# Two opening blocks of a hybrid decoder step joined into one, with its latent projections in split fp32r products

## The chip, the core and the metric

The kernel runs as one program on one core of a Trainium2 chip. The metric is the device time of one execution in microseconds (us), the median of several runs.

## The reference, cut to what matters

The reference computes one layer of a decoder with three branches (latent attention, a gated linear recurrence, cross-attention), for 1024 prompt tokens and 64 sample tokens. The change touches only its start: the normalised input, its first 672 projected columns, and the prompt's memory keys and values.

```python
def rmsnorm(x, g):
    xf = x.astype(jnp.float32)
    y = xf * lax.rsqrt(jnp.mean(xf * xf, axis=-1, keepdims=True) + EPS)
    return (y * g.astype(jnp.float32)).astype(x.dtype)

def memory_kv(mem, g_mem, w_mem_kv):
    kv = jnp.einsum('bmd,de->bme', rmsnorm(mem, g_mem), w_mem_kv)
    ...
def mixer_layer(x, pos, ...):
    h = rmsnorm(x, g_norm)
    z = jnp.einsum('btd,de->bte', h, w_in)
    (cq, ckv_raw, kr, z_a, ...) = jnp.split(z, np.cumsum(SPLITS)[:-1], axis=-1)
    q = jnp.einsum('btr,rhe->bthe', rmsnorm(cq, g_q), w_uq)
    ckv = rmsnorm(ckv_raw, g_kv)
    k_pe = rope(kr, pos)
    ...
```

The first 672 columns of z are 384 of cq (query features), 256 of ckv_raw (latents) and 32 of kr (the rotary key). All values are float32.

## The kernel before, in words

The program is a row of blocks. In a block each engine (TensorE as PE, VectorE as DVE, ScalarE as ACT, GpSimd as POOL, and SyncE as SP, which issues most DMAs) works through its own list in order and waits on semaphores. Between two blocks all engines meet at a barrier, which the trace shows as a branch.

**Block 1** (lines 168 to 292) makes the normalised input with features on the partitions. Eleven token tiles are loaded: eight of the prompt, one of 64 sample tokens, two of the memory tokens. For each, ACT sums the squares (L230) and takes a root (L223), DVE inverts it and scales the tile (L249, L250), PE turns the tile in eight 128x128 transposes (L290), and DVE takes it out of PSUM with a gain (L260), into `hT` (or `hmT` for the memory). SP loads the tokens, then four slabs of weights: two of `w_mem`, and the 672 columns of `w_in` in two pieces.

**Block 2** (lines 296 to 560) has three things in it. First, PE projects `hT` on the 672 columns in six chunks (three of cq, two of ckv, one of kr), each over all 1088 tokens in three spans of 384, 384 and 320 (L509), as plain float32 matmuls. Second, beside it, DVE and ACT split `hT` for later blocks into a high part (rounded to fp32r, a float32 form with fewer bits that PE takes in one pass) and a low part (what is left). They do it chunk by chunk through two staging buffers (L350, L459, L419), and SP writes both parts to DRAM (L390, L392). Two slabs of gate weights are split the same way (L466, L397, L399). Third, PE sums the squares over the features (L520), makes the memory keys and values (L530, 32 float32 matmuls of 512 columns, in two halves), swaps the rotary key (L538), turns the memory keys (L545), and turns the nine latent tiles (L558, L559). DVE normalises cq and ckv between them (L471, the reciprocal L475, the products L477), rotates the key (L484 to L489), and empties PSUM (L491, L495).

**Block 3** is the prompt's attention, whose first PE line is L879. At its start SP brings the low parts back from DRAM into the place of `hT` (L697), for block 4, which makes the gates as split products: high times high, high times low and low times high, all fp32r, added in PSUM (L1061). POOL makes the low part of its weights (L1028). These lines of block 4 are used below as the trace's example of the operations that the change brings into the first block.

Of the kernel before, what the change touches and what calls it, by code (L numbers as in the profile page):

```python
# [66 lines left out]
def build(nc, x_prompt, x_sample, mem_prompt, lat_pool, rope_pool, page_table, state_in, mem_k, mem_v,  # L67
# [4 lines left out]
    with ctx:  # L72
# [4 lines left out]
        def rounded(name, at, chunks, n):  # L77


            assert at % 8 == 0  # L80
            with ExitStack() as placed:
                if at:
                    placed.enter_context(nc.sbuf_tensor(name + "_before", [128, at], F32))
                v = placed.enter_context(nc.sbuf_tensor(name, [128, chunks * n], F32R))
                return v[:, :].rearrange("p (a b) -> p a b", b=n)
# [76 lines left out]
        xt = work.take(11, D)  # L162
        junk = work.take(D)
        pages = work.take(NB * PAGES).bitcast(I32)
        lane = work.take(1)
# [5 lines left out]
        s_slab = [sem(f"slab_loaded{i}") for i in range(4)]  # L171
        w_cols = w_in[0].rearrange("(c p) n -> p c n", p=128)
        m_cols = w_mem[0].rearrange("(c p) n -> p c n", p=128)
        slabs = [m_cols[:, :, 0:512], m_cols[:, :, 512:1024], w_cols[:, :, 0:512], w_cols[:, :, 512:C_ZA]]
        into = Arena(gate_at, gate_end)
        slab = [into.take(DC, 512) for _ in range(3)] + [Arena(WORDS - DC * (C_ZA - 512), WORDS).take(DC, C_ZA - 512)]
# [6 lines left out]
        s_ev = sem("turned_evacuated")  # L183
        s_v1 = sem("vector_chain1")
        tiles = [(x_prompt[0, 128 * i:128 * i + 128, :], 128, hT, 128 * i, gn) for i in range(TILES)]
        tiles += [(x_sample.rearrange("b t d -> (b t) d"), TN, hT, TP, gn)]
        tiles += [(mem_prompt[0, 128 * i:128 * i + 128, :], 128, hmT, 128 * i, gm) for i in range(2)]
        with nc.Block() as block:
            @block.sync
            def _(sp):  # L190
                sp.dma_start(ident, c_ident).then_inc(s_ident, 16)
                for i, (src, rows, _, _, _) in enumerate(tiles):
                    sp.dma_start(xt[0:rows, i, :], src).then_inc(s_x[i], 16)

                for n, src in enumerate(slabs):
                    sp.dma_start(slab[n], src).then_inc(s_slab[n], 16)

            @block.gpsimd
            def _(pool):
# [3 lines left out]
                with nc.allow_non_contiguous_dma(reason="gains, a few words per partition"):  # L203
                    pool.dma_start(gq, g_q.rearrange("a (c p) -> p (a c)", p=128)).then_inc(s_const, 16)
                    pool.dma_start(gkv, g_kv.rearrange("a (c p) -> p (a c)", p=128)).then_inc(s_const, 16)
                    for half in range(2):
                        pool.dma_start(gho[64 * half:64 * half + 64, :], g_ho.rearrange("a v -> v a"))\
                            .then_inc(s_const, 16)
                pool.wait_ge(s_const, 16 * CONSTS)

            @block.scalar
            def _(act):
# [7 lines left out]
                def root(i):  # L220
                    rows = tiles[i][1]
                    act.wait_ge(s_ms, i + 1)
                    nc.scalar.activation(small[0:rows, 32 + i:33 + i], small[0:rows, 16 + i:17 + i], ACT.Sqrt)\  # L223
                        .then_inc(s_rt, 1)
                for i in range(11):
                    rows = tiles[i][1]
                    act.wait_ge(s_x[i], 16)
                    if i:
                        act.wait_ge(s_sq, i)
                    nc.scalar.activation(junk[0:rows, :], xt[0:rows, i, :], ACT.Square,  # L230
                                         accum_out=small[0:rows, i:i + 1]).then_inc(s_sq, 1)
                    if i:
                        root(i - 1)
                root(10)

            @block.vector
            def _(dve):
# [8 lines left out]
                def scale(i):  # L246
# [3 lines left out]
                    nc.vector.tensor_scalar(xt[0:rows, i, :], xt[0:rows, i, :], small[0:rows, 48 + i:49 + i],  # L250
                                            None, ALU.mult).then_inc(s_xn, 1)

                def evacuate(i):
                    _, rows, dst, at, g = tiles[i]
                    for half in range(2):
                        dve.wait_ge(s_tr, 2 * i + half + 1)
                        b = (2 * i + half) % 8
                        src = bank(b).rearrange("p (c t) -> p c t", c=4)[:, :, 0:rows]
                        gain = g[:, 4 * half:4 * half + 4].unsqueeze(2).to_broadcast([128, 4, rows])
                        nc.vector.tensor_tensor(dst[:, 4 * half:4 * half + 4, at:at + rows], src, gain,  # L260
                                                ALU.mult).then_inc(s_ev, 1)
                mean(0)
                for i in range(11):
                    if i + 1 < 11:
                        mean(i + 1)
                    scale(i)
                    if i == 1:
                        dve.wait_ge(s_gain, 32)
                    if i:
                        evacuate(i - 1)  # L270
                evacuate(10)
# [7 lines left out]
            @block.tensor  # L279
            def _(pe):  # L280
                pe.wait_ge(s_ident, 16)
                for i in range(11):
                    rows = tiles[i][1]
                    pe.wait_ge(s_xn, i + 1)
                    for half in range(2):
                        b = (2 * i + half) % 8
                        if 2 * i + half >= 8:
                            pe.wait_ge(s_ev, 2 * i + half - 7)
                        for c in range(4):
                            mm = nc.tensor.transpose(bank(b, at=128 * c, n=rows),  # L290
                                                     xt[0:rows, i, 128 * (4 * half + c):128 * (4 * half + c) + 128],
                                                     ident[0:rows, 0:rows])
                        mm.then_inc(s_tr, 1)

        work = Arena(after_hm, WORDS)
        mvNat = work.take(2, BW)
        mkT = work.take(HC, M)
        after_mem = work.at  # L300
        cqT = work.take(3, T)
        ckvT = work.take(2, T)
        kT = work.take(T)
        rotc = work.take(ROPE)
        cosT = work.take(T)
        sinT = work.take(T)
        after_attn_in = work.at
        sq = [work.take(T) for _ in range(2)]
        rstd = [work.take(T) for _ in range(2)]
        mkNat = work.take(2, BW)  # L310
        krT = work.take(T)
        natural = [work.take(KVL + ROPE) for _ in range(6)]
        over = Arena(after_attn_in, after_attn_in + T)
        natural += [over.take(KVL + ROPE) for _ in range(3)]
        after_prob = after_attn_in + TILES * BW + 4 * 1024
        assert work.at <= after_prob
# [15 lines left out]
        s_v2 = sem("vector_chain2")  # L332
        s_st = sem("latents_stored")
        s_mst = sem("memory_stored")
        chunk_dst = [(cqT[:, 0, :], 2, 0), (cqT[:, 1, :], 2, 128), (cqT[:, 2, :], 2, 256),
                     (ckvT[:, 0, :], 2, 384), (ckvT[:, 1, :], 3, 0), (krT[64:96, :], 3, 128)]
        norms = [(cqT, 3, QL, gq), (ckvT, 2, KVL, gkv)]

        ahead = Arena(after_prob, WORDS)
        wq_pair = ahead.take(3, 2 * (QK + ROPE))  # L340
        wk_pair = ahead.take(2, 2, NOPE)
        wv = ahead.take(2, BW)
        after_ahead = ahead.at
        w_uq_v = w_uq[0].rearrange("(c p) h e -> h p c e", p=128)
        w_uk_v = w_uk[0].rearrange("(c p) h e -> h p c e", p=128)
        s_w = [sem(f"head_weights_loaded{i}") for i in range(2)]
        s_wv3 = sem("value_weights_loaded3")

        def masked(high, x):
# [6 lines left out]
        lD = nc.dram_tensor("h_low_in_dram", [128, DC, T], F32, kind="Internal").ap()  # L356
        high_stage_at = [after_ahead, after_ahead + T]
        low_stage_at = [after_ahead + 2 * T, after_attn_in + 3 * T]
        assert after_ahead + 3 * T <= WORDS - DC * (C_ZA - 512) and all(at % 8 == 0 for at in high_stage_at + low_stage_at)
# [2687 lines left out]
```

## Time and profile before

| | us |
|---|---|
| median of 3 runs (1915.92 to 1918.45) | 1917.43 |
| the profiled execution | 1918.52 |
| its span, first to last instruction | 1916.7 |
| PE busy in it | 1826.4 |
| block 1 (to the first projection) | 37.64 |
| block 2, to the first matmul of block 3 at 173.51 | 135.87 |

A time in the profile is counted from the start of the span. "PE busy" is time with a matmul in flight; "PEld" is the load of a matmul's stationary operand, which runs beside the matmul before it. A wait is listed with what released it: `PE ps L290 <- DVE sb L250` is PE at line 290 waiting for the DVE instruction of line 250. PEclk is the clock that TensorE was granted, 1.00 for 2.4 GHz and 0.50 for 1.2 GHz.

### The profile page before, as it was taken

Reading aid. Unit: us, or ns where it says so; the run is one execution under the profiler, and the core shown is the slowest. Engines: PE = TensorE matmul, PEld = TensorE weight load, DVE = VectorE, ACT = ScalarE, POOL = GpSimd, SP = SyncE. Lnnn points to the kernel's source line nnn. Section 1 sums busy time; section 2 is a strip of 40 time slices with the busy share of each in tenths; the row PEclk is TensorE's granted clock in tenths of the full one; section 3 lists DMA queues with packets and bytes.
Section 4 is the critical chain, followed back from the end, with each engine's and each line's share of the span. In section 5 each row is a group of like instructions: output and inputs, shape, how many; then the busy total and the mean of one; then the engine's idle time right before and its main releaser. Section 6 shows DMA issues by size and latency. Waiting matters only on the chain. (4 is left out here: it accounts for less than half of the span.)

```text
span 1916.7 us, 31869 instructions
## 1 busy us (share of the span) xinstructions
PE 1826.4 (95%) x13615; PEld 1501.4 (78%) x13615; DVE 819.2 (43%) x1540; ACT 596.3 (31%) x1174; POOL 438.1 (23%) x355
## 2 busy tenths in 40 slices
PE   5999999999999889999899999999989999999998
PEld 4654556669998456666678999999889999999986
DVE  5318476650101444445414555555451116651433
ACT  3221344341112433323213443444432223322311
POOL 0000000002221145544019200000034544445200
PEclk8999999999999999999999999999999999999999
DMA  9503100111113356744025522231143334433322
GB/s 300 224 33 112 63 12 12 69 59 44 44 45 109 131 189 215 281 148 148 17 70 145 138 55 66 60 76 42 25 135 83 84 98 147 120 85 83 110 77 88
DMA packets 197671, 193.81 MB, mean 101 GB/s; under 512 B 51644, under 2 KB 159740, under 8 KB 197404
## 3 DMA queue, kind: packets, MB, share of 16 engines
q1 hardware_dynamic: 174284, 138.32, 23.9%
q0 software_dynamic: 20592, 52.63, 9.0%
q8 instruction: 108, 1.77, 0.4%
q10 hardware_dynamic: 2656, 0.84, 0.2%
q14 instruction: 31, 0.25, 0.0%
HBM read 165.02 MB, written 34.02 MB: 104 GB/s over the span
## 5 line engine op out<-in xcount | busy, mean ns | idle before, releaser
L350 DVE TENSOR_SCALAR sb<-sb 128x1024 int32<-128x1024 int32 (+4 forms) x145 | 103.7, 721 | 384.0 <-DMA sb<-in_w_in 152.3
L2795 POOL TENSOR_TENSOR weights_low<-sb 128x1536 fp32r<-128x1536 f32 x42 | 148.1, 3526 | 175.4 <-DVE sb L350 175.4
L1028 POOL TENSOR_TENSOR gate_weights_low<-sb 128x1024 fp32r<-128x1024 f32 x14 | 37.3, 2661 | 540.3 <-DVE sb L350 540.3
L2918 PE MATMUL ps<-h_high_again,weights_high 128*128 128x272 f32 x688 | 142.2, 288 | 2.0 <-ACT weights_high L2834 2.0
L2918 PE MATMUL ps<-h_low,weights_high 128*128 128x272 f32 x688 | 142.3, 288 | 0.0
L2918 PE MATMUL ps<-h_high_again,weights_low 128*128 128x272 f32 x688 | 142.3, 288 | 0.0
L2918 PEld LDWEIGHTS ps<-h_high_again,weights_high 128*128 128x128 f32 x688 | 108.3, 188 | 2.2 <-ACT weights_high L2834 2.2
L2918 PEld LDWEIGHTS ps<-h_high_again,weights_low 128*128 128x128 f32 x688 | 108.4, 188 | 0.0
L2918 PEld LDWEIGHTS ps<-h_low,weights_high 128*128 128x128 f32 x688 | 108.3, 188 | 0.0
L2262 PE MATMUL ps<-h_high_again,recurrence_weights_high 128*128 128x384 f32 (+1 forms) x432 | 105.4, 353 | 2.5 <-PEq L1782 1.2
L2834 ACT CAST weights_high<-sb 128x1536 fp32r<-128x1536 f32 (+1 forms) x44 | 64.2, 1460 | 106.4 <-POOL weights_low L2795 103.0
L2262 PE MATMUL ps<-h_high_again,recurrence_weights_low 128*128 128x384 f32 (+1 forms) x432 | 96.4, 332 | 0.0
L2262 PE MATMUL ps<-h_low,recurrence_weights_high 128*128 128x384 f32 (+1 forms) x432 | 96.3, 331 | 0.0
L1134 POOL DMA_INDIRECT sb<-in_cache_kv_latent,sb x64 | 60.8, 950 | 145.6 <-PE ps L1693 74.0
L509 PE MATMUL ps<-sb 128*128 128x384 f32 (+3 forms) x288 | 89.8, 475 | 2.5 <-DMA sb<-in_w_in 2.5
L913 PE MATMUL ps<-sb 96*128 96x512 f32 (+3 forms) x192 | 76.2, 506 | 8.8 <-ACT sb L745 8.1
L1061 PE MATMUL ps<-h_high,gate_weights_low 128*128 128x384 f32 (+1 forms) x384 | 84.3, 328 | 0.0
L509 PEld LDWEIGHTS ps<-sb 128*128 128x128 f32 (+1 forms) x288 | 51.5, 180 | 40.6 <-issue 11.0
L2262 PEld LDWEIGHTS ps<-h_high_again,recurrence_weights_high 128*128 128x128 f32 x432 | 71.4, 190 | 13.7 <-issue 7.9
L2806 POOL TENSOR_TENSOR sb<-sb 128x544 f32<-128x544 f32 x32 | 44.6, 1395 | 159.0 <-DVE sb L2693 158.7
L1061 PE MATMUL ps<-h_high,gate_weights_high 128*128 128x384 f32 x360 | 79.0, 327 | 0.7 <-PEq L684 0.7
L1061 PE MATMUL ps<-h_low,gate_weights_high 128*128 128x384 f32 x360 | 79.5, 329 | 0.0
(352 smaller groups left out, 3938.8 us busy)
## 6 DMA issues: line engine op xcount, KB each, us to landing
sb<-in_w_in SPq DMA_DIRECT2D x82, 512.0 KB, 4.2
sb<-in_w_branch SPq DMA_DIRECT2D x48, 256.0 KB, 4.5
sb<-in_x_prompt SPq DMA_DIRECT2D x16, 512.0 KB, 4.9
values_by_level<-values POOLq DMA_DIRECT2D x56, 128.0 KB, 4.1
sb<-values_by_level POOLq DMA_DIRECT2D x7, 896.0 KB, 7.6
out<-sb SPq DMA_DIRECT2D x10, 512.0 KB, 2.8
h_low_in_dram<-h_low_staged SPq DMA_DIRECT2D x8, 544.0 KB, 3.2
h_high_in_dram<-h_high_staged SPq DMA_DIRECT2D x8, 544.0 KB, 4.0
```

The source lines that it names most:

```text
L350: return nc.vector.tensor_scalar(high.bitcast(I32), x.bitcast(I32), -4096, None, ALU.bitwise_and)
L509: mm = nc.tensor.matmul(bank(4 * (n % 2) + k, cols, 0, tn, r0), slab[sl][:, c, col:col + cols], hT[:, c, t0:t0 + tn], start=c == 0, stop=c ...
L913: mm = nc.tensor.matmul(bank(slot + b, n=cols), q[0:QK, 128 * j:128 * j + 128], k[0:QK, 512 * b:512 * b + cols], start=True, stop=diag >= 512)
L1028: nc.gpsimd.tensor_tensor(flat(zLowR[n % 3]), flat(zLow[n % 3]), flat(zHigh[n % 3]), ALU.subtract)\
L1061: mm = nc.tensor.matmul(bank(4 * (n % 2) + s, n=tn), w[:, c, :], x[:, t0:t0 + tn], start=c == 0 and part == 0, stop=c == DC - 1 and part == 2)
L1134: pool.indirect_dma_start(out=lat[slot][:, a, :], out_offset=None, in_=lat_rows, in_offset=bass.IndirectOffsetOnAxis(ap=rows, axis=0)).the ...
L2262: mm = nc.tensor.matmul(bank(s, n=tn), w[a][:, c, :], x[c][:, t0:t0 + tn], start=c == 0 and term8 == 0, stop=c == DC - 1 and term8 == 2)
L2795: nc.gpsimd.tensor_tensor(flat(wLowR[slot]), flat(wLow[slot]), flat(wHigh[slot]), ALU.subtract)\
L2806: nc.gpsimd.tensor_tensor(y, y, term[:, i - 1, :], ALU.add).then_inc(s_ba, 1)
L2834: nc.scalar.copy(flat(wHighR[slot][:, c0:DC + 4]), flat(wHigh[slot][:, c0:DC + 4])).then_inc(s_wh, 1)
L2918: mm = nc.tensor.matmul(bank(4 * (k % 2) + s, n=HS2), w[:, c, :], x[:, t0:t0 + HS2], start=c == 0 and part == 0, stop=c == DC - 1 and part ...
```

## The change

The two blocks become one. Its parts are:

- **Loading.** Tokens go through four slots instead of eleven, so a later tile waits until an earlier one has left its slot (SP waits on `tile_turned`). The 672 columns of `w_in` come as three pieces of 160, 256 and 256 columns between the first tokens. The second half of the memory weights is loaded after the last projection.
- **Splitting.** DVE takes a turned tile out of PSUM into one of two buffers of 128 tokens; ACT rounds it into `hFirst` (high); POOL subtracts (low, `hLow`). `hLow` stays on the chip, in the place where `hT` was and where block 4 reads it. The high part goes to DRAM in three DMAs. The weights are rounded by ACT and subtracted by DVE.
- **Projecting.** 18 units (three token spans by six chunks), each of 24 fp32r matmuls: three products of eight. PE turns three tiles, then alternates: a unit, a tile's turn, until all eleven are turned; then the units that are left.
- **The rest.** The latents' sums of squares come right after the projections, then the first memory half, then the sums of cq. DVE normalises cq after the rotary key instead of before.

The diff, cut to the loops that set the order on each engine:

```diff
-            @block.tensor
-            def _(pe):
-                for n, (_, sl, col) in enumerate(chunk_dst):
...
-                    for k, (t0, tn) in enumerate(TOKEN_SPANS):
                         for c in range(DC):
-                            mm = nc.tensor.matmul(bank(4 * (n % 2) + k, cols, 0, tn, r0),
-                                                  slab[sl][:, c, col:col + cols], hT[:, c, t0:t0 + tn],
-                                                  start=c == 0, stop=c == DC - 1)
+                def project(u):
+                    s, n = u // len(CHUNKS), u % len(CHUNKS)
+                    _, _, _, piece, high, low = CHUNKS[n]
+                    t0, tn = TOKEN_SPANS[s]
+                    if n == 0:
+                        pe.wait_ge(s_hl, 3 * s + 3)
+                    if s == 0:
+                        pe.wait_ge(s_wd, piece + 1)
+                    if u >= 6:
+                        pe.wait_ge(s_c_ev, u - 5)
+                    for part, (w, x) in enumerate(((high, hFirst), (high, hLow), (low, hFirst))):
+                        for c in range(DC):
+                            mm = nc.tensor.matmul(bank(u % 6, n=tn), w[:, c, :], x[:, c, t0:t0 + tn],
+                                                  start=part == 0 and c == 0, stop=part == 2 and c == DC - 1)
                     mm.then_inc(s_c, 1)
+                for i in range(AHEAD1):
+                    turn(i)
+                for u in range(PROJECTIONS):
+                    project(u)
+                    if AHEAD1 + u < 11:
+                        turn(AHEAD1 + u)
...
+                pe.wait_ge(s_c_ev, KV_DONE)
+                feature_sums(1, 0)
+                pe.wait_ge(s_ev, 22)
                 memory(0)
+                pe.wait_ge(s_c_ev, PROJECTIONS)
+                feature_sums(0, 2)
...
+            @block.gpsimd
+                for i in range(TILES + 1):
+                    rows = tiles[i][1]
+                    pool.wait_ge(s_hh, i + 1)
+                    nc.gpsimd.tensor_tensor(hLow[:, :, 128 * i:128 * i + rows], raws[i % 2][:, :, 0:rows],
+                                            hFirst[:, :, 128 * i:128 * i + rows].bitcast(F32), ALU.subtract).then_inc(s_hl, 1)
...
+            @block.scalar
+                def tile_high(i):
+                    rows = tiles[i][1]
+                    act.wait_ge(s_ev, 2 * i + 2)
+                    nc.scalar.copy(hFirst[:, :, 128 * i:128 * i + rows], raws[i % 2][:, :, 0:rows]).then_inc(s_hh, 1)
...
+                weights_high(0)
+                for i in range(AHEAD1):
+                    tile_high(i)
+                tile_square(3)
+                tile_root(3)
+                weights_high(1)
+                weights_high(2)
+                for u in range(PROJECTIONS):
+                    if 4 + u < 11:
+                        tile_square(4 + u)
+                        tile_root(4 + u)
+                    chunk_out(u)
+                    if AHEAD1 + u <= TILES:
+                        tile_high(AHEAD1 + u)
...
+            @block.vector
+                def evacuate(i):
+                    if 2 <= i <= TILES:
+                        dve.wait_ge(s_hl, i - 1)
...
+                evacuate(0)
+                scale(2)
+                evacuate(1)
+                weights_low(0)
+                evacuate(2)
...
             @block.sync
-                for c in range(DC):
-                    sp.dma_start(hLowR[c].bitcast(F32), lD[:, c, :]).then_inc(s_hr, 16)
```

On PE, the list before has all eleven turns (L290), the barrier, and then the projections (L509), six chunks of three spans; here the end of the turns and the first chunk, in rows as `order` prints them, with the semaphores waited for:

```order
L290 MATMUL ps<-sb 128x128 [waits turned_evacuated]
L290 MATMUL ps<-sb 128x128 x3
L188 UNCONDITIONAL_BRANCH
L499 UNCONDITIONAL_BRANCH [waits barrier_Pool_Activation_PE_DVE_SP_release]
L509 MATMUL ps<-sb 128x384 [waits slab_loaded2]
L509 MATMUL ps<-sb 128x384 x15
L509 MATMUL ps<-sb 128x320 x8
```

The first projection waits for the barrier and for its slab of weights.

In the changed kernel PE's list (L589 a turn, L606 a unit) goes on after three turns, at their third:

```order
L589 MATMUL ps<-sb 128x128 [waits turned_evacuated,tokens_scaled]
L589 MATMUL ps<-sb 128x128 x3
L589 MATMUL ps<-sb 128x128 [waits turned_evacuated]
L589 MATMUL ps<-sb 128x128 x3
L606 MATMUL ps<-h_high_first,latent_weights_high_rest 128x384 [waits latent_weights_split,h_split]
L606 MATMUL ps<-h_high_first,latent_weights_high_rest 128x384 x7
L606 MATMUL ps<-h_low,latent_weights_high_rest 128x384 x8
L606 MATMUL ps<-h_high_first,latent_weights_low_rest 128x384 x8
L589 MATMUL ps<-sb 128x128 [waits turned_evacuated,tokens_scaled]
```

The first projection stands after three turns instead of eleven, and waits for the low parts of three tiles (`h_split`, by POOL) and of the first weight piece (by DVE).

On DVE, between the features' means and the memory keys, there stood before (L475 a reciprocal, L477 its products, L484 to L489 the rotary key, L491 the memory keys):

```order
L475 RECIPROCAL sb<-sb 128x1088 [waits root_over_features]
L477 SCALAR_TENSOR_TENSOR sb<-sb 128x1088 [waits vector_chain2]
L477 SCALAR_TENSOR_TENSOR sb<-sb 128x1088 x2
L484 TENSOR_TENSOR sb<-ps,sb 32x768 [waits rotary_tables_loaded,rotary_key_swapped,latents_normalised]
L484 TENSOR_TENSOR sb<-ps,sb 32x320
L486 TENSOR_TENSOR sb<-sb 32x1088 [waits vector_chain2]
L487 TENSOR_TENSOR sb<-sb 32x1088 [waits vector_chain2]
L488 COPY sb<-sb 128x128 [waits vector_chain2]
L489 COPY sb<-sb 32x64 [waits vector_chain2]
L491 COPY sb<-ps 128x1024 [waits memory_key_turned]
```

In the changed kernel (L545 the mean of cq, L564 to L569 the rotary key, L551 and L553 the reciprocal and products of cq):

```order
L545 TENSOR_SCALAR sb<-ps 128x768 [waits squares_over_partitions,latents_normalised]
L545 TENSOR_SCALAR sb<-ps 128x320
L564 TENSOR_TENSOR sb<-ps,sb 32x768 [waits rotary_tables_loaded,rotary_key_swapped]
L564 TENSOR_TENSOR sb<-ps,sb 32x320
L566 TENSOR_TENSOR sb<-sb 32x1088 [waits vector_chain1]
L567 TENSOR_TENSOR sb<-sb 32x1088 [waits vector_chain1]
L568 COPY sb<-sb 128x128 [waits vector_chain1]
L569 COPY sb<-sb 32x64 [waits vector_chain1]
L551 RECIPROCAL sb<-sb 128x1088 [waits root_over_features]
L553 SCALAR_TENSOR_TENSOR sb<-sb 128x1088 [waits vector_chain1]
L553 SCALAR_TENSOR_TENSOR sb<-sb 128x1088 x2
L572 COPY sb<-ps 128x1024 [waits memory_key_turned]
```

The reciprocal and the three products of cq moved behind the rotary key, right ahead of the copy of the memory keys.

## Rows read from the trace of the kernel before

**Rows 1.** The page: busy us, share of the span, instructions by engine

```profile
PE 1826.4 (95%) x13615; PEld 1501.4 (78%) x13615; DVE 819.2 (43%) x1540; ACT 596.3 (31%) x1174; POOL 438.1 (23%) x355
```

**Rows 2.** Busy time of each engine in chosen stretches; the first line names the columns

```profile
core 0: us, PE busy (x) PEld busy (x) DVE busy (x) ACT busy (x) POOL busy (x), PEclk, DMA share, GB/s
0.00:11.30 11.30, 0.00 (x0) 0.00 (x0) 1.24 (x5) 6.15 (x10) 4.56 (x11) 1.00 0.84 254
11.30:26.00 14.70, 10.52 (x55) 8.95 (x56) 12.36 (x30) 8.65 (x21) 0.00 (x0) 1.00 1.04 359
26.00:37.60 11.60, 7.00 (x35) 5.77 (x33) 10.46 (x28) 1.65 (x5) 0.00 (x0) 0.56 1.06 380
37.60:41.00 3.40, 3.36 (x6) 1.85 (x7) 3.33 (x4) 0.00 (x0) 0.00 (x0) 0.50 0.67 162
41.00:127.30 86.30, 86.30 (x284) 49.67 (x282) 16.55 (x17) 17.91 (x22) 0.00 (x0) 1.00 0.45 157
127.30:167.30 40.00, 40.00 (x111) 19.36 (x110) 27.35 (x18) 9.01 (x11) 0.00 (x0) 1.00 0.04 14
...
480.00:520.00 40.00, 40.00 (x243) 40.00 (x242) 5.48 (x6) 7.70 (x11) 9.95 (x3) 1.00 0.21 53
```

**Rows 3.** PE's longest wait, from 0 to 220 us: in total, times, longest (us)

```profile
PE ps L290 <- DVE sb L250: 17.5, 8, 11.3
```

**Rows 4.** Timeline of the first block: start, us, engine, line, operation, idle before

```profile
11.34 3.65 PE L290 MATMUL ps<-sb 128*128 128x128 f32 x16 [11.34 <-DVE sb L250]
...
14.46 1.29 DVE L260 TENSOR_TENSOR sb<-ps,sb 128x512 f32<-128x512 f32 x2 [2.12 <-DMA sb<-in_g_mem_norm]
...
20.95 1.09 PE L290 MATMUL ps<-sb 128*128 128x128 f32 x8 [0.21 <-DVE sb L250]
...
37.64 89.81 PE L509 MATMUL ps<-sb 128*128 128x384 f32 x288 [2.46 <-DMA sb<-in_w_in]
```

**Rows 5.** Timeline of the second block's end, PE and DVE

```profile
127.37 9.41 PE L520 MATMUL ps<-sb 128*128 128x384 f32 x30
...
136.62 13.90 PE L530 MATMUL ps<-sb 128*128 128x512 f32 x32
...
150.44 2.01 PE L538 MATMUL ps<-sb 32*32 32x384 f32 x6
...
159.76 1.36 DVE L484 TENSOR_TENSOR sb<-ps,sb 32x768 f32<-32x768 f32 x2
...
164.05 0.18 DVE L489 COPY sb<-sb 32x64 f32<-32x64 f32 x1
...
167.30 1.22 DVE L491 COPY sb<-ps 128x1024 f32<-128x1024 f32 x1 [3.07 <-PE ps L545]
...
173.51 11.82 PE L879 MATMUL ps<-sb 128*128 128x384 f32 x32 [1.50 <-PEq L379]
```

**Rows 6.** Groups of instructions up to 175 us: busy us, mean ns | idle before

```profile
L475 DVE RECIPROCAL sb<-sb 128x1088 f32<-128x1088 f32 x2 | 13.9, 6950 | 1.2 <-ACT sb L444 1.2
...
L459 DVE TENSOR_TENSOR h_low_staged<-sb 128x1088 fp32r<-128x1088 f32 x8 | 10.3, 1292 | 0.3
...
L477 DVE SCALAR_TENSOR_TENSOR sb<-sb 128x1088 f32<-128x1088 f32 x5 | 6.5, 1348 | 0.1
...
L419 ACT CAST h_high_staged<-sb 128x1024 fp32r<-128x1024 f32 x2 | 2.0, 1057 | 0.0
```

**Rows 7.** POOL's subtraction in block 4: ns min/median/max of 14

```profile
L1028 POOL TENSOR_TENSOR gate_weights_low<-sb x14: 2389/2402/3323, 425.0 to 580.8; 128x1024 fp32r<-128x1024 f32 x14
```

**Rows 8.** Timeline around the longest of these

```profile
473.42 0.69 DVE L350 TENSOR_SCALAR sb<-sb 128x1024 int32<-128x1024 int32 x1 [12.45 <-DMA sb<-in_w_in]
474.03 1.22 DVE L1022 TENSOR_TENSOR sb<-sb 128x1024 f32<-128x1024 f32 x1
474.19 3.32 POOL L1028 TENSOR_TENSOR gate_weights_low<-sb 128x1024 fp32r<-128x1024 f32 x1 [10.74 <-DVE sb L350]
```

**Rows 9.** The low parts' read, of the DMA issues up to 220 us: count, KB each, median us to landing

```profile
h_low<-h_low_in_dram SPq DMA_DIRECT2D x8, 544.0 KB, 7.5
```

More of the change, by code:

```diff
@@ new lines, in build @@
+        weights_at = work.at
+        qsum_at = work.at + 2 * T
+        rstd = [Arena(qsum_at + k * T, WORDS).take(T) for k in range(2)]
+        work = Arena(qsum_at + 2 * T, WORDS)
+        mkNat = work.take(2, BW)
+        krT = work.take(T)
+        naturals_at = work.at
+        natural = [work.take(KVL + ROPE) for _ in range(6)]
+        over = Arena(after_attn_in, after_attn_in + T)
+        natural += [over.take(KVL + ROPE) for _ in range(3)]
+        after_prob = after_attn_in + TILES * BW + 4 * 1024
@@ new lines, in build @@
+        assert work.at <= after_prob
+        ahead = Arena(after_prob, WORDS)
+        wq_pair = ahead.take(3, 2 * (QK + ROPE))
+        wk_pair = ahead.take(2, 2, NOPE)
+        wv = ahead.take(2, BW)
+        after_ahead = ahead.at
+        w_uq_v = w_uq[0].rearrange("(c p) h e -> h p c e", p=128)
+        w_uk_v = w_uk[0].rearrange("(c p) h e -> h p c e", p=128)
+        SLOT = [0, 1, 2, 3, 0, 1, 2, 3, 0, 2, 3]
+        FREED = [SLOT[:i][::-1].index(SLOT[i]) if SLOT[i] in SLOT[:i] else None for i in range(11)]
@@ new lines, in build @@
+        into = Arena(gate_at + DC * T, gate_end)
+        slab = [into.take(DC, 512), Arena(after_ahead, WORDS).take(DC, 512)]
+        pages = into.take(NB * PAGES).bitcast(I32)
+        junk = Arena(after_ahead + DC * WA, WORDS).take(D // 2).bitcast(BF16)
+        lane = Arena(after_ahead + DC * WA + D // 2, WORDS).take(1)
+        sq_q = [Arena(gate_at + c * T, WORDS).take(T) for c in range(3)]
+        sq_kv = [Arena(after_hm, WORDS).take(T), kT]
+        gate_raw_at = [gate_at + 3 * T + 2 * n * DC * 128 for n in range(2)]
@@ L435, in _ @@
-                for n in range(2, 5):
-                    act.wait_ge(s_ssum, n - 1)
-                    square(n)
+                with nc.allow_non_contiguous_dma(reason="gains, a few words per partition"):
+                    act.dma_start(gn, g_norm.rearrange("a (c p) -> p (a c)", p=128)).then_inc(s_gain, 16)
+                    act.dma_start(gm, g_mem.rearrange("a (c p) -> p (a c)", p=128)).then_inc(s_gain, 16)
+                act.dma_start(pages, page_table.rearrange("b n -> (b n)").unsqueeze(0).to_broadcast([128, NB * PAGES]))\
+                    .then_inc(s_page, 16)
@@ new lines, in _ @@
+                act.wait_ge(s_hd, 48)
+                act.wait_ge(s_c_ev, PROJECTIONS)
+                for c in range(2):
+                    square(cqT[:, c, :], sq_q[c])
+                root(1)
+                square(cqT[:, 2, :], sq_q[2])
+                for n in range(2):
+                    memory(n)
+                root(0)
+                for n in range(2):
+                    act.wait_ge(s_z[n], 16)
+                    nc.scalar.copy(gateHighR[n], gateRaw[n]).then_inc(s_gh, 1)
@@ L446, in _ @@
+                for n in range(2, 4):
                     memory(n)
@@ L468, in _, with mean @@
-                for k, (x, chunks, width, g) in enumerate(norms):
-                    dve.wait_ge(s_ssum, 3 * k + chunks)
-                    for y, src in zip(token_pieces(rstd[k]), spans(4 * k)):
+                chain = Chain(dve, s_v1)
+                def mean(i):
+                    rows = tiles[i][1]
+                    dve.wait_ge(s_sq, i + 1)
+                    nc.vector.tensor_scalar(small[0:rows, 16 + i:17 + i], small[0:rows, i:i + 1],
+                                            1.0 / D, EPS, ALU.mult, ALU.add).then_inc(s_ms, 1)
@@ new lines, in _ @@
+                evacuate(2)
+                mean(3)
+                scale(3)
+                weights_low(1)
+                weights_low(2)
+                for u in range(8):
+                    if 4 + u < 11:
+                        mean(4 + u)
+                    evacuate(AHEAD1 + u)
+                    if 4 + u < 11:
+                        scale(4 + u)
+                dve.wait_ge(s_page, 32)
+                for j in range(4):
+                    chain.link(nc.vector.tensor_copy(rows_of_page[32 * j:32 * j + 32, :],
+                                                     pages[32 * j:32 * j + 32, :].rearrange("p (n j) -> p n j", j=4)[:, :, j]))
```

465 lines of the change are left out of this document (227 added, 238 removed).

## The prediction

> **What bounds the kernel now.** The page comes first: TensorE is busy for 95% of the span, no other engine for half of it [rows 1]. So a change pays if it fills TensorE's idle time or shortens its work, and I looked for where TensorE idles. The busy time by stretch shows it: up to 37.6 us TensorE has 10.5 + 7.0 us of turns and is idle otherwise, while from 41 us to the end of the second block it is busy all the time, at full clock [rows 2]. The waits say what held it in the opening: DVE's scaling of the tiles 17.5 us [rows 3]. The slab of projection weights held the first projection another 2.46 [rows 4]. So block 1 is a start-up chain (load, square, root, scale, turn) with the weights arriving last, and block 2 is TensorE's own 135.9 us. The timeline gives the marks: first turn at 11.34, first projection at 37.64 [rows 4], sums of squares at 127.37, the memory keys' copy at 167.30, block 3 at 173.51 [rows 5].
>
> **The change part by part.** I follow TensorE from the first turn to block 3.
>
> *The entrance.* The first turn stays at 11.34: its chain (load, square, mean, root, scale) is the same. The first projection now waits for three tiles split by POOL. DVE's first evacuation begins at 14.46, held by a gain vector that came late [rows 4]. In the changed kernel fewer long token rows stand ahead of that small DMA, so it may come sooner, but not to any use before the turn is done: 16 transposes take 3.65 [rows 4], so 8 are done at 13.2. Between 13.2 and 14.5 I take 13.8. Then follow the evacuation (1.3 [rows 4]), the rounding on ACT (1.06 for 1024 elements [rows 6]) and three subtractions on POOL, one after the other. Each takes 2.40 alone and 3.32 with a two-input DVE operation beside it [rows 7, 8], so 7.2 to 10.0; I take 8.1, near the lower end, because only one such DVE operation falls there (the first weight piece: 1280 elements by 1.292 for 1088 [rows 6], 1.5 us). Five handovers at 0.1, an estimate from the 0.08 between DVE's end at 474.11 and POOL's start [rows 8], add 0.4. The first projection thus starts at 24.7, with ends of 22.8 and 26.9. The weights aren't later: three tiles and the first piece are 2.2 MB, 8.8 us at the 254 GB/s of the first stretch [rows 2], and ACT and DVE split the piece in 1.3 + 1.5 us.
>
> By the Trainium skill, SBUF — State Buffer, section "Who interferes with whom", a GpSimd instruction and a DVE instruction with two SBUF inputs exclude each other for the whole instruction, which speaks against putting the subtraction on POOL. Here the trace shows 0.92 us lost beside a DVE operation of 1.22, so most of it, and the two-input evacuations read one input from PSUM. By the rule in full the entrance would be some 1.5 us later, 26.2, inside the ends above.
>
> *The projections.* Before: 89.81 us of float32 matmuls [rows 4]. After: 18 units of 24 are 432 fp32r matmuls over the same spans as block 4's gates, which run at 40.00 us for 243 [rows 2], 164.6 ns each with a load of its own for every matmul. That makes 71.1 us. The clock was at 0.50 for the first 3.4 us of the projections [rows 2]; I charge the same 1.7 us of loss again, the ends being 0 and 3.4. Between the units stand eight turns: 1.09 us each at full clock [rows 4] and 0.16 for the changeovers, an estimate with ends 0 and 0.5, so 10.0.
>
> Nothing in this loop is slower than TensorE. A unit and a turn take 24 x 0.1646 + 1.25 = 5.2 us. POOL needs 2.4 to 3.3 of them, ACT at most 3 (a square of 1.05 like the cast, a cast of 1.06, a short copy and root), DVE 2.3 (evacuation 1.3, scaling under 1). The second span needs tiles 3 to 5 only after six units, 31 us, and they are ready after three. A token's slot is free when its earlier tile is turned, 20 us ahead of need. So SP's new waits on turns hold back only later tokens and the weights of block 3, which are wanted 100 us later. The projections end at 24.7 + 1.7 + 71.1 + 10.0 = 107.5, against 127.37.
>
> *The tail.* From 127.37 to 167.30 TensorE is busy throughout (40.00 of 40.00 [rows 2]) and its matmuls are the same ones in another order, so 39.9 us move as they are: the memory keys' copy could start at 147.4. What is late next is DVE, whose normalisation of cq now comes after the rotary key. The sums for it end after 2/5 of 9.25, the memory half 13.82, and 3/5 of 9.25 [rows 5]: 130.6. The rotary matmuls take 2.0, DVE's rotary chain 4.5 (159.76 to 164.23 [rows 5]), the reciprocal 6.95 and three products 3.9 [rows 6]: 148.0. So DVE is 0.6 late. ACT's root for it is ready before, since the two memory copies ahead of it wait for matmuls that end at 125.0. If ACT and DVE add a wait that I don't see, it costs what it lasts; I allow 0 to 4.
>
> From the copy to block 3 it is 6.2 us [rows 5], unchanged, so block 3 starts at 148.0 + 6.2 = 154.2 instead of 173.51: 19.3 earlier.
>
> *What costs or gives nothing.* DVE's masks and splits of the old block 2 and the casts on ACT lay beside busy TensorE, and so do the new ones. The low parts' way to DRAM and back goes; the eight reads [rows 9] fell into the start of block 3, where SP next waits for TensorE anyway. I take 0, with 1 us of gain as the other end. The memory weights' second half now leaves after the last projection, but is wanted only after the first half and the sums of cq, 23 us later; its 2 MB need 6 us at 359 GB/s [rows 2]. The later blocks are chained to block 3 and shift with it.
>
> *The sum.* The profiled execution took 1918.52; less 19.3 it is 1899.2. It lies 1.1 above the median of the runs, 1917.43, which would give 1898.1. I say 1899.
>
> **The rivals.**
>
> *The feeding is late.* The entrance is a chain over five engines, and one more late DMA (the gains came at 14.46 for that reason) or a blocked POOL moves everything behind it. At 7 us the time is 1906. For it: block 1 waited for just such things [rows 3]. Against: the chain's pieces are all in the trace, with 4 us between their ends.
>
> *DVE becomes the bound of the tail.* It is late by 0.6 in my sum already; a wait of 4 more gives 1903. Against: its four long pieces are fixed times.
>
> *Better than I think.* Entrance at 22.8, no changeovers, no loss to the clock, no lag of DVE: 1.9 + 1.3 + 1.7 + 0.6 = 5.5 less, 1894.
>
> *The products don't gain.* If the short runs of eight between turns lost the gates' rate and a unit cost as much as the float32 it replaces (89.81/432 = 208 ns a matmul), 18.7 go and the time is 1918. Against: the gates reload an operand for every matmul too, and keep 164.6.
>
> *Slower: the low clock.* In 26 to 37.6, with TensorE busy for 7.0 of 11.6 us, it had a clock of 0.56; under steady work after 41 it had 1.00 [rows 2]. If waits in the joined loop keep it at 1.2 GHz, every 2 us there cost 1: from 39 us on the gain is gone, and with all products at that level it is 71.1 - 19.3 = 51.8 slower, 1970. Against: by the periods above TensorE waits for nobody in the loop. The Trainium skill, TensorE: Matmul & The Clock Gate, section "HAM oscillation — how this bites in real kernels", describes this case, bursts with waits between them that put the clock back each time; the trace agrees for the turns of block 1, and shows nothing like it in a loop as full as this one.
>
> **How the numbers follow.** My forecast, 1895 to 1904, has 0.60; late feeding 0.13; DVE's tail 0.10; better 0.10; no gain from the products 0.03; the low clock 0.04. A difference within 0.2% (3.8 us) can't be told from none. All but the last two are faster by more: 0.93, with 0.03 for the same and 0.04 for slower. The range 1891 to 1908 takes in the ends of the entrance (2 us either way), the changeovers (1.3 down, 2.7 up), the clock and DVE's wait, and with them the faster rivals.
>
> **What would show it.** In the changed profile: the first unit (L606) at 23 to 27 us; its matmuls about 165 ns apart with no wait for POOL in units 2 to 18; the last unit done at 106 to 109; TensorE busy from there to the turn of the memory keys; block 3's first matmul at 153 to 156; the stretch from there to the end unchanged within 1 us. I would be wrong if TensorE waits in the loop, if PEclk stays under 1.00 after the first units, or if DVE's products of cq end well after the memory keys are turned.

## The result and the profile after

The changed kernel takes 1901.16 us (median of 4 runs, 1900.07 to 1903.48) against 1917.31 for the kernel before on the same chip: a ratio of 0.9916, with a 95% interval of 0.9904 to 0.9928. It is faster by 16 us; the forecast was 1899, range 1891 to 1908. The profiled execution took 1900.07, with a span of 1898.3.

| | before | forecast | after |
|---|---|---|---|
| first projection starts | 37.64 | 24.7 | 23.90 |
| last projection ends | 127.37 | 107.5 | 105.31 |
| memory keys' copy starts | 167.30 | 148.0 | 149.79 |
| block 3 starts | 173.51 | 154.2 | 157.21 |
| from there to the end of the span | 1743.2 | same | 1741.1 |

The page of the changed kernel, busy us, share and instructions by engine, for [rows 1]:

```profile
PE 1805.0 (95%) x13759; PEld 1518.6 (80%) x13759; DVE 810.2 (43%) x1523; ACT 602.6 (32%) x1184; POOL 465.8 (25%) x366
```

TensorE is busy 21.4 us less, but the span is only 18.4 shorter: it idles 3.0 more than before. The stretches, with the columns of [rows 2], show where:

```profile
11.30:26.00 14.70, 7.14 (x31) 6.08 (x32) 11.46 (x17) 9.27 (x13) 8.25 (x3) 0.77 1.06 400
26.00:106.00 80.00, 80.00 (x494) 79.17 (x493) 20.71 (x44) 25.43 (x48) 13.26 (x6) 0.98 0.35 106
106.00:150.00 44.00, 41.20 (x119) 20.04 (x117) 31.72 (x18) 10.35 (x13) 6.53 (x2) 0.99 0.41 143
150.00:157.00 7.00, 4.26 (x15) 2.17 (x15) 3.44 (x7) 0.80 (x2) 0.00 (x0) 0.50 0.00 0
```

The loop is full, 80.00 of 80.00. The end of the tail isn't, and in its last 7 us the granted clock is 0.50, the 1.2 GHz level. PE's timeline (start, us, engine, line, operation, idle before) first for the entrance, for [rows 4]:

```profile
11.61 3.98 PE L589 MATMUL ps<-sb 128*128 128x128 f32 x16 [11.61 <-DVE sb L490]
...
23.90 2.93 PE L606 MATMUL ps<-h_high_first,latent_weights_high_rest 128*128 128x384 f32 x8 [6.86 <-POOL h_low L369]
26.62 2.76 PE L606 MATMUL ps<-h_low,latent_weights_high_rest 128*128 128x384 f32 x8
29.18 1.65 PE L606 MATMUL ps<-h_high_first,latent_weights_low_rest 128*128 128x384 f32 x8
30.67 1.03 PE L589 MATMUL ps<-sb 128*128 128x128 f32 x8
31.46 0.76 PE L606 MATMUL ps<-h_high_first,latent_weights_high_rest 128*128 128x384 f32 x3
```

After 6.86 us without work TensorE does its first products at half speed: groups of eight start 2.72 and 2.56 us apart, then 1.49. A turn costs 0.79 (30.67 to 31.46). The granted clock (the third column from the end) was 0.50 when the products began:

```profile
23.00:26.00 3.00, 2.10 (x7) 2.10 (x8) 2.65 (x3) 3.00 (x2) 0.85 (x1) 0.50 1.06 391
```

In the tail (L622 the sums of squares, L667 the latent tiles):

```profile
105.31 3.82 PE L622 MATMUL ps<-sb 128*128 128x384 f32 x12
...
146.58 0.44 PE L667 MATMUL ps<-sb 128*128 128x128 f32 x2
146.95 0.24 PE L668 MATMUL ps<-sb 32*128 32x32 f32 x1
151.44 0.69 PE L667 MATMUL ps<-sb 128*128 128x128 f32 x2 [4.24 <-DVE sb L576]
...
152.30 0.69 PE L667 MATMUL ps<-sb 128*128 128x128 f32 x2
...
157.21 3.54 PE L983 MATMUL ps<-sb 128*128 128x384 f32 x5 [1.51 <-PEq L307]
```

Four latent tiles are done, then PE waits 4.24 for DVE to empty a bank (L576), and the matmuls behind that wait are slow, 0.69 instead of 0.44. DVE in the same stretch, for [rows 5], and under it the only work of POOL there:

```profile
131.72 1.28 DVE L566 TENSOR_TENSOR sb<-sb 32x1088 f32<-32x1088 f32 x1
133.04 3.32 DVE L567 TENSOR_TENSOR sb<-sb 32x1088 f32<-32x1088 f32 x1
136.39 2.26 DVE L568 COPY sb<-sb 128x128 f32<-128x128 f32 x1
138.68 0.18 DVE L569 COPY sb<-sb 32x64 f32<-32x64 f32 x1
138.90 6.95 DVE L551 RECIPROCAL sb<-sb 128x1088 f32<-128x1088 f32 x1
145.89 3.88 DVE L553 SCALAR_TENSOR_TENSOR sb<-sb 128x1088 f32<-128x1088 f32 x3
149.79 1.23 DVE L572 COPY sb<-ps 128x1024 f32<-128x1024 f32 x1
...
132.03 6.53 POOL L374 TENSOR_TENSOR first_gate_low<-sb,first_gate_high 128x1024 fp32r<-128x1024 f32 x2 [72.42 <-ACT first_gate_high L469]
```

L566 and L567 have the same form and size, yet one takes 1.28 and the other 3.32; the small copy takes 2.26 and ends where POOL's work ends (138.56). POOL is making the low parts of two pieces of gate weights (L374), once ACT has made the high parts.

### The profile page after: what moved, and what is told of

Its sections match the earlier page's. It is cut to its first block and busy times, and to the rows that moved or that the text cites. A ratio compares the mean times of both kernels' runs of the same rounds, so it can differ in the third digit from the quotient of the medians.

```text
span 1898.3 us, 32139 instructions
## 1 busy us (share of the span) xinstructions
PE 1805.0 (95%) x13759; PEld 1518.6 (80%) x13759; DVE 810.2 (43%) x1523; ACT 602.6 (32%) x1184; POOL 465.8 (25%) x366
## 5 line engine op out<-in xcount | busy, mean ns | idle before, releaser
L292 DVE TENSOR_SCALAR sb<-sb 128x1536 int32<-128x1536 int32 (+3 forms) x135 | 94.9, 708 | 347.6 <-DMA sb<-in_w_branch 150.4
L2899 POOL TENSOR_TENSOR weights_low<-sb 128x1536 fp32r<-128x1536 f32 x42 | 148.0, 3525 | 175.2 <-DVE sb L292 175.2
L2797 DVE TENSOR_TENSOR sb<-ps,sb 128x544 f32<-128x544 f32 x48 | 34.6, 722 | 100.2 <-PE ps L3047 95.1
L2950 ACT ACTIVATE sb<-ps 128x544 f32<-128x544 f32 x44 | 27.5, 625 | 149.6 <-PE ps L3022 149.6
```

Of the source, the lines that this page charges most:

```text
L2899: nc.gpsimd.tensor_tensor(flat(wLowR[slot]), flat(wLow[slot]), flat(wHigh[slot]), ALU.subtract)\
```

## The experiments

Theory A: POOL's two subtractions hold DVE, and DVE then holds the latent tiles. Theory B: the order on DVE is to blame, whatever POOL does. Theory C: the cold clock at the entrance costs 2 to 3 us; theory D: it costs nothing that shows. Ratios are to the kernel before on the same chip (median 1916.81 for the first four experiments, 1916.99 for the rest).

**The gate subtractions behind the rotary key.**

```diff
                 pool.wait_ge(s_const, 16 * CONSTS)
+                pool.wait_ge(s_kpe, 1)
                 for n in range(2):
```

> One wait is added: GpSimd's two subtractions for the gate weights wait until the rotary key is done. Theory A (in the changed kernel these subtractions hold DVE's two-input and copy instructions of the rotary chain: the sum took 3.32 us instead of 1.28, the copy 2.26 instead of 0.23, so DVE came 4.1 us later to the latent tiles, TensorE idled 4.2 us and its clock fell): the sum and the copy are back at 1.28 and 0.23, the rotary chain takes 4.5 instead of 8.5, TensorE waits under 1 us for the latent tiles and turns them at 0.54 us each, and block 3 starts at 151.5 to 152.5 us instead of 157.21; time about 1896, 5 less than the changed kernel's 1901.2. Theory B (the lag comes from DVE's order alone, since the normalisation of cq now stands behind the rotary key): the order is untouched, so block 3 starts at 157 and the time stays at 1901.

Measured: 1896.2 (1895.49 to 1898.68), 0.9892 [0.9875, 0.9908]. The timeline of this kernel, of DVE, POOL and PE:

```profile
131.37 1.28 DVE L567 TENSOR_TENSOR sb<-sb 32x1088 f32<-32x1088 f32 x1
132.69 1.28 DVE L568 TENSOR_TENSOR sb<-sb 32x1088 f32<-32x1088 f32 x1
134.00 0.23 DVE L569 COPY sb<-sb 128x128 f32<-128x128 f32 x1
...
134.48 6.95 DVE L552 RECIPROCAL sb<-sb 128x1088 f32<-128x1088 f32 x1
...
145.38 1.23 DVE L573 COPY sb<-ps 128x1024 f32<-128x1024 f32 x1
...
134.59 4.66 POOL L375 TENSOR_TENSOR first_gate_low<-sb,first_gate_high 128x1024 fp32r<-128x1024 f32 x2 [75.32 <-DVE sb L570]
```

The held operations are back at 1.28 and 0.23. POOL now lies beside the reciprocal; both run at their own speed (6.95, and 2 x 2.33). The copy starts 4.41 earlier, 4.07 of it from the two operations and about 0.35 from an entrance that came earlier in this execution (the loop ends at 104.96 instead of 105.31). Block 3 starts at 151.25, 5.96 earlier; the remaining 1.55 is the tiles, which keep the full clock. The order on DVE is unchanged, so A is shown and B, the order alone, falls. The slowest run here, 1898.68, is below the fastest of the change, 1900.07, though the two intervals touch (0.9908 and 0.9904).

**Sums of cq first, so that DVE normalises cq ahead of the rotary key**, the order before the change, on PE, ACT and DVE; POOL as in the change.

```diff
                 feature_mean(0)
+                normalise(0)
...
-                normalise(0)
                 dve.wait_ge(s_mk_t, 1)
...
                 pe.wait_ge(s_ev, 22)
-                memory(0)
                 pe.wait_ge(s_c_ev, PROJECTIONS)
                 feature_sums(0, 2)
+                memory(0)
```

> The sums of cq go ahead of the first memory half on TensorE, and DVE normalises cq before the rotary key, as the kernel before did; the rest of the change stays, GpSimd's subtractions too. If DVE's lateness is all that the tail lost, then DVE is done with its chain before the memory keys are turned (at about 145 us), whoever held it, and block 3 starts at 151.3 (145.1 + 6.2) instead of 157.2: time about 1895.4. Theory A expects GpSimd's subtractions to lengthen a two-input DVE instruction here too, now without cost; theory B expects no instruction to be longer than in the kernel before. If the lag has another cause, block 3 stays at 157 and the time at 1901.

Measured: 1893.09 (1892.62 to 1898.62), 0.9882 [0.9864, 0.9901]; block 3 at 150.95, about as expected, the whole 2.3 lower. Its timeline:

```profile
130.54 7.23 DVE L552 SCALAR_TENSOR_TENSOR sb<-sb 128x1088 f32<-128x1088 f32 x3
...
144.72 1.23 DVE L571 COPY sb<-ps 128x1024 f32<-128x1024 f32 x1 [2.44 <-PE ps L653]
...
129.65 5.71 POOL L374 TENSOR_TENSOR first_gate_low<-sb,first_gate_high 128x1024 fp32r<-128x1024 f32 x2 [70.45 <-ACT first_gate_high L468]
```

POOL holds DVE here as well, the three products take 7.23 instead of 3.88; but now DVE waits 2.44 for PE afterwards, so it costs nothing. This lock, one engine's operation kept waiting by the other's, costs time in the tail only where DVE has no slack. The order on DVE therefore matters too, but only together with the lock: the run before this one keeps the order, this one keeps the lock, and neither has the long wait.

**Units in float32**: one product of eight matmuls with the high parts, the two products with low parts left out.

```diff
-                    for part, (w, x) in enumerate(((high, hFirst), (high, hLow), (low, hFirst))):
...
+                    for c in range(DC):
+                        mm = nc.tensor.matmul(bank(u % 6, n=tn), high[:, c, :].bitcast(F32),
+                                              hFirst[:, c, t0:t0 + tn].bitcast(F32), start=c == 0, stop=c == DC - 1)
```

> Each unit's three fp32r products are replaced by one product of the high parts read as float32 (the two products with low parts are left out); loading, splitting, turns and order stay. What fp32r is worth by itself: a unit of 384 columns takes 5.1 us instead of 4.2, one of 320 4.3 instead of 3.5, together 87.7 instead of 71.6, so the loop ends 16 us later, at 121.5 instead of 105.3, and block 3 starts at 173: time about 1917, the gain gone. Rival: the joining alone carries the gain and the faster products only move waits; then the time stays within 4 us of 1901.

Measured: 1918.65 (1914.53 to 1924.17), 1.001 [1.0, 1.002]. Its PE timeline:

```profile
30.58 1.04 PE L589 MATMUL ps<-sb 128*128 128x128 f32 x8
31.45 5.33 PE L605 MATMUL ps<-h_high_first,latent_weights_high_rest 128*128 128x384 f32 x16
...
120.14 3.82 PE L621 MATMUL ps<-sb 128*128 128x384 f32 x12
...
172.08 13.15 PE L982 MATMUL ps<-sb 128*128 128x384 f32 x34 [1.54 <-PEq L307]
```

A unit takes 5.16 (31.45 to the next turn at 36.61) instead of 4.31 (31.46 to 35.77 in the change). The loop ends 7.2 before that of the kernel before, but the tail gives back 5.8 to DVE's wait and the clock, as in the change. Joining the blocks in float32 thus has nothing left that the time can show; the fp32r products are worth 14.8 at the loop's end (105.31 against 120.14).

**All eleven turns ahead of the units.**

```diff
-                for i in range(AHEAD1):
+                for i in range(11):
                     turn(i)
                 for u in range(PROJECTIONS):
                     project(u)
-                    if AHEAD1 + u < 11:
-                        turn(AHEAD1 + u)
```

(ACT's squares and casts of the later tiles likewise stand ahead of its copies.)

> All eleven tiles are turned before the first unit; products, split and loading stay. What the interleaving is worth: the turns then run at the pace of the split (evacuation, rounding, subtraction, about 3 us a tile), the first unit starts at 43 to 48 us instead of 23.9, the units take 71 us without turns between them, the loop ends at 115 to 120 instead of 105.3, and block 3 starts 10 to 15 us later: time 1911 to 1916. Rival: only the time of the turns themselves matters (6.3 us, spent ahead instead of between); then the loop ends at 105 to 107 and the time stays within 2 us of 1901.

Measured: 1925.03 (1922.97 to 1925.56), 1.0038 [1.0024, 1.0053]: slower than before, and 9 us over my upper figure. Its PE timeline and its clock by stretch:

```profile
34.97 1.97 PE L589 MATMUL ps<-sb 128*128 128x128 f32 x8 [1.64 <-DVE sb L490]
38.58 1.97 PE L589 MATMUL ps<-sb 128*128 128x128 f32 x8 [1.64 <-DVE sb L490]
...
54.23 2.91 PE L606 MATMUL ps<-h_high_first,latent_weights_high_rest 128*128 128x384 f32 x8
...
127.64 3.82 PE L620 MATMUL ps<-sb 128*128 128x384 f32 x12
```

```profile
23.00:54.20 31.20, 14.51 (x64) 11.93 (x65) 21.64 (x40) 18.09 (x29) 14.05 (x7) 0.50 0.54 155
```

A tile every 3.61 us, at a granted clock of 0.50 all the time. The trace shows a ring of DVE and ACT behind this: a tile's evacuation on DVE (36.30, 1.37 us), its rounding on ACT (37.70, 1.05), the square of a later tile on ACT (38.65, 1.05 and 0.19 to read it out), its mean on DVE (39.83), and only then the next evacuation (39.91); the scaling that the next turn waits for stands behind the evacuation on DVE. I had reckoned with 3 us a tile, a first unit at 43 to 48 and a loop 10 to 15 longer; the first unit starts at 54.23. Spread between the units, the same turns cost 0.79 each and wait for nothing: 22.3 us at the loop's end.

**Filler matmuls in the wait before the first unit**: 24 fp32r matmuls whose results nobody uses, in the change itself.

```diff
                     turn(i)
+                pe.wait_ge(s_wh, 1)
+                for _ in range(24):
+                    nc.tensor.matmul(bank(5, n=SPAN), highB[:, 0, 0:128], highFlat[:, 0:SPAN], start=True, stop=True)
```

> In the changed kernel, 24 fp32r matmuls of 384 columns on the first weight piece (their result is overwritten) fill TensorE's wait between the third turn and the first unit. Theory C: the first unit ran its first 5.3 us at 1.2 GHz because TensorE had idled, and this costs 2.6 us; with the wait filled, the first unit starts at the same 23.9 with its matmuls 0.17 us apart, the loop ends at 102.7 instead of 105.3, and the time is 1898.6. Rival D: the clock's loss comes again somewhere else, or the fillers end late and push the first unit back; then the loop ends at 105 or later and the time stays at 1901 or above. The tail keeps its lag here.

Measured: 1899.06 (1898.1 to 1902.27), 0.9899 [0.9881, 0.9918]. **The same fillers in the kernel with the sums of cq first:**

> The sums of cq ahead of the first memory half, as in the earlier run, and the fillers together. If the two gains are independent (5.8 us of the tail, 2.6 of the clock), block 3 starts at 148.3 to 148.8 and the time is 1890.5; if theory C is wrong, it stays at that run's 1893.

Measured: 1894.41 (1893.17 to 1895.75), 0.9878 [0.9859, 0.9897]. The PE timelines, first of the fillers in the change, then of those with the sums first:

```profile
17.32 4.64 PE L615 MATMUL ps<-latent_weights_high_rest 128*128 128x384 f32 x24
23.77 2.25 PE L607 MATMUL ps<-h_high_first,latent_weights_high_rest 128*128 128x384 f32 x8 [1.81 <-POOL h_low L370]
```

```profile
17.10 5.55 PE L614 MATMUL ps<-latent_weights_high_rest 128*128 128x384 f32 x24
23.63 1.67 PE L606 MATMUL ps<-h_high_first,latent_weights_high_rest 128*128 128x384 f32 x8 [0.98 <-POOL h_low L370]
25.14 1.58 PE L606 MATMUL ps<-h_low,latent_weights_high_rest 128*128 128x384 f32 x8
26.56 1.58 PE L606 MATMUL ps<-h_high_first,latent_weights_low_rest 128*128 128x384 f32 x8
27.97 1.04 PE L589 MATMUL ps<-sb 128*128 128x128 f32 x8
...
148.66 7.74 PE L986 MATMUL ps<-sb 128*128 128x384 f32 x19 [1.51 <-PEq L308]
```

In the second kernel the wait shrinks to 0.98 and the first unit runs at full clock: 4.34 us to the next turn, at a granted clock of 1.00, against 6.77 in the change. That is 2.4 us that the cold clock took, and block 3 starts 2.29 earlier than with the sums first alone (148.66 against 150.95). In the first kernel 1.81 us of waiting was left, the clock fell (0.77 from 23 to 26, 0.75 from 26 to 30), and 0.9 of the 2.4 came back; its loop ends at 104.27, between the forecasts of C (102.7) and D (105 or later). So C holds in the trace, but the times don't confirm it: 1894.41, for which C said 1890.5, is no better than 1893.09. What follows block 3 took 1743.1 us in the profiled execution with fillers and 1739.9 in the one without. Differences of 2 us at block 3 are below what the time of the whole can tell.

**The first weight piece split after the third evacuation**, with the sums of cq first:

```diff
                 evacuate(1)
-                weights_low(0)
                 evacuate(2)
+                weights_low(0)
```

> The sums of cq first, and DVE's subtraction for the first weight piece moved behind the third tile's evacuation. In the changed kernel that subtraction took 2.90 us instead of 1.5, beside GpSimd's, and held the third evacuation. Theory A: the third tile leaves PSUM 1 us earlier, GpSimd's second subtraction takes 2.4 again, and the first unit starts at 22.8 to 23.2 instead of 23.9: 1 us less than the run with the sums first, 1892. Rival: the subtraction is held by GpSimd in its new place as well and the first unit then waits for the weights instead; it starts at 23.9 or later and nothing is won.

Measured: 1893.36 (1890.4 to 1894.08), 0.9868 [0.9847, 0.9888]. The first unit starts at 23.53, not 22.8 to 23.2, and 0.14 before that of the run with the sums first alone (23.67). POOL and DVE's split of the weight piece in the change, then POOL here:

```profile
15.44 5.91 POOL L369 TENSOR_TENSOR h_low<-tile_turned,h_high_first 128x1024 fp32r<-128x1024 f32 x2 [9.82 <-ACT h_high_first L402]
21.50 2.35 POOL L369 TENSOR_TENSOR h_low<-tile_turned,h_high_first 128x1024 fp32r<-128x1024 f32 x1 [0.15 <-ACT h_high_first L402]
...
16.25 2.90 DVE L512 TENSOR_TENSOR latent_weights_low_rest<-latent_weights_rest,latent_weights_high_rest 128x1280 fp32r<-128x1280 f32 x1
```

```profile
15.24 4.67 POOL L369 TENSOR_TENSOR h_low<-tile_turned,h_high_first 128x1024 fp32r<-128x1024 f32 x2 [9.62 <-ACT h_high_first L402]
20.08 3.40 POOL L369 TENSOR_TENSOR h_low<-tile_turned,h_high_first 128x1024 fp32r<-128x1024 f32 x1 [0.17 <-ACT h_high_first L402]
```

The first two subtractions are 1.24 shorter, and the third, now beside DVE's split (18.84 to 21.26, itself 2.42 long), 1.05 longer. The lock isn't removed by moving one of the two partners by a place; it falls on the next.

**Sums first, fillers and the later split together.**

> All three edits together. By the theories 1893.1 - 2.6 - 1 = 1889.5, with block 3 at 147.3 to 148.3. If the fillers (which end at about 23 us) now stand in the way of an earlier first unit, the two entrance edits don't add up and the time is that of the better one, 1890.5.

Measured: 1889.87 (1889.12 to 1893.2), 0.9856 [0.9835, 0.9878], the best of the versions run, and 11.3 under the change. Its PE timeline:

```profile
23.94 2.93 PE L606 MATMUL ps<-h_high_first,latent_weights_high_rest 128*128 128x384 f32 x8 [2.68 <-POOL h_low L370]
...
150.04 6.15 PE L986 MATMUL ps<-sb 128*128 128x384 f32 x14 [1.51 <-PEq L308]
```

That the time meets the 1889.5 of the theories is luck. The fillers end at 21.26, the first unit still waits for POOL, 2.68 us long, the granted clock from 23 to 26 us is 0.56, and the first unit takes 5.60 to the next turn. Block 3 starts at 150.04, not at 147.3 to 148.3, and later than with the sums first and the fillers (148.66); what follows it took 1738.8, the shortest of all executions here. The interval overlaps those of the three other kernels with the sums first, so only the step from the change to these kernels is certain, not what the entrance edits add.

## Why the prediction was right, and the step that failed

**The entrance held.** Forecast 24.7, measured 23.90. The first evacuation came at 12.81 instead of 13.8, no longer held by the gains, and the 8.1 us on POOL were 8.26. What I had cost as one operation of 1.5 us on DVE took 2.90, since POOL held it too. It delayed the third evacuation to 19.07, but POOL was idle for only 0.15 before its third subtraction, so this cost next to nothing. The Trainium skill, SBUF — State Buffer, section "Who interferes with whom", says that the port pair which DVE and GpSimd share is an exclusive lock, and that the order of issue decides who is blocked; the trace agrees, with 2.90 for DVE, begun 0.81 after POOL, and 5.91 for two subtractions of 2.40. The 26.2 that the prediction gave for this rule in full was too late: 0.9 of the 1.5 added for it was in the 8.1 already.

**The loop was better.** Its end came at 105.31 against 107.5, 2.2 early: 0.8 from the entrance; eight turns at 0.79 instead of 1.25, 3.7 (a turn lasts 1.03, but the next unit starts 0.79 after it); against that 0.8 more for the cold clock (about 2.5 instead of 1.7), and 1.5 more for the products and the rest. The rate of the gates carried over to the short runs between turns; the rivals "the products don't gain" and "the low clock" are both out, the loop being full and its clock 0.98. The clock fell where I had charged it, at the entrance. The Trainium skill, TensorE: Matmul & The Clock Gate, section "HAM oscillation — how this bites in real kernels", describes bursts of matmuls with waits between them, each of which starts cold. Nearest to that here are the turns placed first: every one ran at the low clock, 0.50 for 31 us, though it didn't fall anew each time but never rose.

**The failing step is "So DVE is 0.6 late".** TensorE's part of the tail moved as forecast (39.7 us to the latent tiles, 39.9 said). But DVE's copy came 4.7 after the memory keys were turned, because the chain of the rotary key ("its four long pieces are fixed times") was priced as in the trace before, where POOL had nothing to do from 11.3 to 167.3 [rows 2]. I had followed POOL's new subtractions of the tokens and weighed the exclusion in one direction, DVE slowing POOL; I didn't look where the gate weights' subtractions went (they had been DVE's in block 2) nor price the other direction, POOL stopping DVE. It cost 4.07 on DVE. The prediction had named this as a sign of being wrong: DVE's products of cq end at 149.77, the memory keys are turned at 145.09.

**A cost that I had no step for** is what the wait does afterwards: 4.24 us of idle TensorE brought the clock to 0.50, and the last five tiles took 0.86 (151.44 to 152.30) instead of 0.54 each. The step from the copy to block 3 became 7.4 instead of 6.2. Together the tail lost 5.2 and the loop gave 2.2: block 3 is 3.0 later than forecast. This is the rival "DVE becomes the bound of the tail" (1903), in part masked by a better loop.

**The rest** was 1741.1 against 1743.2. Over the profiled executions here it lies between 1738.8 and 1744.3, so a 2 us gain can't be read into it; where that comes from stays open. In the best version the runs differ in step with their granted clock (1889.12 at 0.993, 1893.2 at 0.990), but with the turns first they don't (1922.97 at 0.979, 1925.03 at 0.988), and it wasn't tested.

So the mechanism was right for the entrance and the loop and wrong for the tail, and that the time came within 2 us of 1899 is luck: the tail cost 5.2 more than forecast, the loop and the entrance gave back 2.2, and the unexplained rest another 2.1. The range had room for such a tail: it took in a wait of DVE of up to 4.

By parts, at block 3: joining the blocks gave 7.2, the fp32r products 14.8, and the tail took back 5.8. That is the 16.3 of the trace.

## What to carry to other kernels

When a change gives POOL elementwise work, price it against every DVE operation beside it, in both directions, and give POOL a place beside a DVE operation that it can't hold, such as the long reciprocal here. Where a wait of a few microseconds appears on TensorE, add the slow matmuls behind it. And look for slack on the held engine before repairing the lock: with the sums first the same lock cost nothing.

## What the runs showed of the hardware

- A subtraction on POOL held DVE operations with two SBUF inputs (1.28 to 3.32; three products from 3.88 to 7.23) and SBUF copies with one (0.23 to 2.26), but not the reciprocal (6.95 with and without). DVE in turn held POOL (2.33 to 3.40). The copies surprised me; the Trainium skill, SBUF — State Buffer, section "Who interferes with whom", lists them among the operations that can take the shared pair.
- Before the first unit, a wait of 0.98 us behind fillers was followed by a granted clock of 1.00 (23 to 26 us), one of 1.81 by 0.77, one of 2.68 by 0.56, and one of 6.86 without fillers by 0.50. Each is one execution.
- The granted clock can miss this: with the later split of the weights it reads 1.00 from 23 to 30 us, while the first groups of eight start 2.72 and 2.57 apart, as at 0.50 in the change.
- Turns alone, 1.97 us of work in every 3.61, stayed at a granted clock of 0.50 for 31 us; the same turns between units cost 0.79. Whether the waits or the transposes themselves kept the clock down wasn't separated.
